# Two token mixers rebuilt: one placed between weight slabs, the other run as one stream of sixteen heads

## Chip, cores and metric

One core of one Trainium2 chip runs the whole program in one launch. The metric is device time in microseconds (us) from the first to the last instruction, with what lies around it; lower is better.

## What is computed

The input is 256 tokens of 1024 fp32 values (two tiles of 128 tokens, t = 0 and 1). A first block of two layers comes first and is not touched. The second block is two layers, each a feed-forward, a mixer and a feed-forward. Its mixers are what this case is about:

```python
# even layer
proj = rmsnorm(x, ev_norm[i]) @ ev_w_in[i]            # 1024 -> 2560: u, v, q, k, v_b, 512 wide each
u, v = jnp.split(jax.nn.gelu(a_uv), 2, axis=-1)
out_a = mixer_gmlp(u, v, ev_sgu_norm[i], ev_w_s[i], ev_b_s[i])
out_b = mixer_diff(...)   # 4 heads, each softmax(q0 k0) - lam * softmax(q1 k1), rotary q and k
mix = jnp.concatenate([out_a, out_b], axis=-1) @ ev_w_out[i]
# odd layer
proj = rmsnorm(x, od_norm[i]) @ od_w_in[i]            # 1024 -> c_q 256, c_kv 128, k_pe 32, gq 512, gk 128, gv 128
q = (rmsnorm(c_q, od_cq_norm[i]) @ od_w_uq[i])        # 8 heads of 96
kv = (rmsnorm(c_kv, od_ckv_norm[i]) @ od_w_ukv[i])    # 8 heads of 64 + 64
out_c = gqa_attention(q, k, v_c)                      # "MLA": 8 heads, normed and partly rotated
out_d = gqa_attention(qd, kd, vd)                     # "GQA": 8 query heads on 2 key heads, axial rotary
mix = jnp.concatenate([out_c, out_d], axis=-1) @ od_w_out[i]
```

## The kernel before

Every engine runs its own list of instructions in the order in which the Python code issues them. There is no scheduler: an instruction waits for its semaphores, and all behind it on that engine wait with it.

**Weights.** A weight matrix is read in units of 128 x 1024 fp32 (512 KB). SyncE loads a unit into one of 12 `raw` buffers. ScalarE (ACT) rounds it into `hi` (line 313), VectorE (DVE) computes the rest `lo = raw - hi` (line 315), both in a ring of six (`SPL`). TensorE (PE) then makes three matmuls where one would do (`passes`, line 336): hi x left_hi, lo x left_hi, hi x left_lo. `split_to` and `split_ahead` issue the splits up to a distance ahead of use; they stand in the same queues of ACT and DVE as everything else. A slab of 512 output columns is four units and, over both tiles, 48 matmuls.

**Slabs.** `slab` does tile 0 through all four units and then tile 1. `slab_by_unit` does both tiles unit by unit, and calls `hook(j)` after each unit: what the hook issues stands between the units in every engine's queue. The mixers of the first block are built that way already. The two mixers of the second block use `project`: whole slabs with `slab`, and after some of them a block of other work (`after={...}`): norms over q and k together (`group_norm`), rotary (`rope`), transposes (`turn_heads`). Only when all slabs are through does `attention` run, head by head: scores (line 1281), exponentials, transposes of the probabilities (line 1327), values (line 1345); in the even mixer with two maps per head and their difference on DVE. Then both halves of the result are normed and turned together (`turn_to_aT`, line 762), and `project_out` multiplies by the output weights, 96 matmuls. In the odd mixer the eight GQA heads come first, with norms and rotary of the MLA keys and queries between heads 0 to 4 (`between=[...]`), then the MLA heads.

Matmuls in plain fp32 (scores, values) stand in the trace as two records each. `L102` is the line of the helper through which most ACT and DVE instructions go; they are told apart by their tiles.

## Time and profile before

| | |
|---|---|
| median of 3 runs | 2513.24 us (2509.03 to 2515.67) |
| profiled execution, its own time | 2508.19 us |
| its span | 2506.9 us |
| mean granted TensorE clock in it | 0.953 |
| even mixer, from the first transpose of x to that of the next stage | 1628.8 to 1757.0, 128.2 us |
| odd mixer, the same | 2142.2 to 2309.4, 167.2 us |

A stage's length is read on PE, from its first transpose of x (line 794) to the next stage's. The granted clock is 1.00 at 2.4 GHz and 0.50 at 1.2 GHz. Times within the trace are counted from the start of the span.

### The profile page before, as it was taken

What the parts mean: (1) busy time and instruction counts of PE and PEld (TensorE: products, weight loads), DVE (VectorE), ACT (ScalarE), POOL (GpSimd) and SP (SyncE); (2) the same over time, 40 slices, a digit from 0 to 9 for tenths busy, and PEclk for the clock granted to TensorE, in tenths of its full rate; (3) what the DMA queues carried; (4) which work ended last, traced back from release to release, by engine and by line L of the source; (5) the groups of instructions that cost most, each with busy time, mean ns of one, the idle gap of its engine ahead of it and who ended that gap; (6) DMA issues with size and microseconds to landing.
All of it is one profiled execution on the core that took longest, in us unless ns stands there. A gap on an engine that the chain in (4) does not pass through costs nothing.

```text
span 2506.9 us, 35000 instructions
## 1 busy us (share of the span) xinstructions
PE 2332.2 (93%) x10641; PEld 1910.1 (76%) x10641; DVE 1750.0 (70%) x2301; ACT 1401.3 (56%) x2042; POOL 42.5 (2%) x69
## 2 busy tenths in 40 slices
PE   6999998995899999999999799997999999779998
PEld 5777887774788888888888588775887788657887
DVE  4877776755799998998999755586555555665554
ACT  4545443543777778778777554463544544534543
POOL 1000110000000000000000000000000000000000
PEclk8999998996999999999999899997999999859999
DMA  8855884732799999999999655542565555302651
GB/s 295 294 168 191 294 303 168 283 113 69 252 366 352 352 366 352 358 363 352 360 358 366 238 185 188 180 147 64 189 196 185 163 190 162 129 25 68 198 187 51
DMA packets 411196, 571.47 MB, mean 228 GB/s; under 512 B 28103, under 2 KB 324465, under 8 KB 410962
## 3 DMA queue, kind: packets, MB, share of 16 engines
q1 hardware_dynamic: 401200, 543.13, 64.8%
q0 software_dynamic: 6960, 23.79, 3.1%
q10 hardware_dynamic: 2930, 3.22, 0.4%
q8 instruction: 56, 0.92, 0.2%
q14 instruction: 50, 0.41, 0.0%
HBM read 568.98 MB, written 1.05 MB: 227 GB/s over the span
## 4 chain that ended last, share of the span: by engine, by line
PE 84%; DVE 9%; ACT 4%; issue 1%; DMA 1%; SPq 1%; ACTq 0%; DVEq 0%
PE bank L336 73%; DVE lo L315 2%; DVE small L102 1%; ACT xn L102 1%; DVE proj L102 1%; PE bank L524 1%; DVE xn L102 1%; PE bank L2025 1%; PE bank L1281 1%; PE bank L1345 1%; PE bank L2077 1%; PE bank L794 1%; DVE rope_tmp L102 1%; SPq L262 1%; PE bank L2133 1%
## 5 line engine op out<-in xcount | busy, mean ns | idle before, releaser
L315 DVE TENSOR_TENSOR lo<-raw,hi 128x1024 fp32r<-128x1024 f32 x997 | 1176.1, 1221 | 189.8 <-ACT hi L313 175.1
L313 ACT ACTIVATE hi<-raw 128x1024 fp32r<-128x1024 f32 x997 | 1003.4, 1054 | 180.7 <-PE bank L336 172.4
L336 PE MATMUL bank<-hi,aT_hi 128*128 128x512 f32 x2032 | 817.9, 403 | 18.4 <-DVE aT_lo L102 12.1
L336 PE MATMUL bank<-hi,aT_lo 128*128 128x512 f32 x2032 | 794.7, 391 | 0.0
L336 PE MATMUL bank<-lo,aT_hi 128*128 128x512 f32 x2032 | 793.1, 390 | 0.0
L336 PEld LDWEIGHTS bank<-hi,aT_hi 128*128 128x128 f32 x2032 | 384.7, 189 | 100.8 <-issue 12.6
L336 PEld LDWEIGHTS bank<-hi,aT_lo 128*128 128x128 f32 x2032 | 383.6, 189 | 81.7
L336 PEld LDWEIGHTS bank<-lo,aT_hi 128*128 128x128 f32 x2032 | 385.3, 190 | 77.0 <-issue 3.6
L336 PE MATMUL bank<-hi,hidT_hi 128*128 128x512 f32 x792 | 312.6, 395 | 6.6 <-DVE hidT_lo L534 5.6
L336 PE MATMUL bank<-lo,hidT_hi 128*128 128x512 f32 x792 | 311.1, 393 | 0.0
L336 PE MATMUL bank<-hi,hidT_lo 128*128 128x512 f32 x792 | 310.9, 393 | 0.0
L336 PEld LDWEIGHTS bank<-hi,hidT_hi 128*128 128x128 f32 x792 | 150.4, 190 | 38.8 <-DVE hidT_lo L534 6.6
L336 PEld LDWEIGHTS bank<-hi,hidT_lo 128*128 128x128 f32 x792 | 150.5, 190 | 31.9
L336 PEld LDWEIGHTS bank<-lo,hidT_hi 128*128 128x128 f32 x792 | 150.6, 190 | 31.0
L513 DVE SCALAR_TENSOR_TENSOR hid<-silu_g,r_keep,bank 128x256 f32<-128x256 f32 x88 | 41.8, 475 | 159.8 <-ACT silu_g L503 159.8
L503 ACT ACTIVATE silu_g<-bank,r_keep 128x256 f32<-128x256 f32 x88 | 41.5, 471 | 181.2 <-PE bank L336 181.1
L532 ACT ACTIVATE hidT_hi<-bank 128x512 fp32r<-128x512 f32 x55 | 32.9, 598 | 182.6 <-PE bank L524 182.6
L534 DVE TENSOR_TENSOR hidT_lo<-bank,hidT_hi 128x512 fp32r<-128x512 f32 x55 | 38.0, 691 | 134.5 <-ACT hidT_hi L532 134.5
L2013 ACT ACTIVATE silu_g<-bank 128x256 f32<-128x256 f32 x88 | 33.8, 385 | 111.1 <-PE bank L336 111.1
L102 ACT ACTIVATE probs<-bank,small 128x128 f32<-128x128 f32 (+1 forms) x64 | 28.0, 443 | 60.9 <-DVE small L102 60.9
L2031 ACT ACTIVATE hidT_hi<-bank 128x256 fp32r<-128x256 f32 x88 | 33.9, 386 | 50.3 <-PE bank L2025 50.3
L1013 DVE SCALAR_TENSOR_TENSOR acc_sum<-ada_slot,c_cols,acc_sum 128x512 f32<-128x512 f32 x70 | 52.5, 751 | 7.9 <-DMA ada_slot<-ada_w 5.7
(260 smaller groups left out, 1678.9 us busy)
## 6 DMA issues: line engine op xcount, KB each, us to landing
raw<-moe_w_gate SPq DMA_DIRECT2D x352, 256.0 KB
raw<-moe_w_up SPq DMA_DIRECT2D x352, 256.0 KB
raw<-moe_w_down SPq DMA_DIRECT2D x176, 512.0 KB
raw<-ffn_w_gu SPq DMA_DIRECT2D x352, 256.0 KB
raw<-ffn_w_down SPq DMA_DIRECT2D x110, 512.0 KB
raw<-ada_w SPq DMA_DIRECT2D x56, 512.0 KB
raw<-w_in SPq DMA_DIRECT2D x56, 512.0 KB
ada_slot<-ada_w POOLq DMA_DIRECT2D x40, 512.0 KB, 6.2
```

What stands on the lines that cost most here:

```text
L102: return self.did(op(*args, **kw))
L262: sp.dma_start(dst(raw[slot]), src).then_inc(raw_full[slot], 32 // len(parts))
L313: act.activation(hi[u % SPL][:, :], raw[r % RAW][:, :], ACTF.Copy).then_inc(hi_done, 1)
L315: dve.tensor_tensor(lo[u % SPL][:, :], raw[r % RAW][:, :], hi[u % SPL][:, :].bitcast(F32), ALU.subtract).then_inc(lo_done, 1)
L336: ins = pe.matmul(bank, left[a], right[b], start=first and n == 0, stop=last and n == 2)
L503: act.activation(silu_g[:, t, :], psum[t][:, 0:STEP_F], ACTF.Silu, scale=scale(t) if scale else 1.0).then_inc(ffn["ev"].silu, 1)
L513: ins = dve.scalar_tensor_tensor(out=hid[:, t, :], in0=silu_g[:, t, :], scalar=weight(t), in1=up, op0=ALU.mult, op1=ALU.mult)
L532: act.activation(hidT[0][:, :], psum[2][:, :], ACTF.Copy).then_inc(ffn["ev"].hi, 1)
L534: dve.tensor_tensor(hidT[1][:, :], psum[2][:, :], hidT[0][:, :].bitcast(F32), ALU.subtract).then_inc(ffn["ev"].lo, 1)
L1013: ins = dve.scalar_tensor_tensor(out=acc[:, :], in0=src, scalar=c, in1=acc[:, :], op0=ALU.mult, op1=ALU.add)
L2013: act.activation(silu_g[:, g % 2, :], psum[g % 2][:, 0:STEP_F], ACTF.Silu).then_inc(ev.silu, 1)
L2031: act.activation(hidT[0][:, 0:S], psum[2][:, 0:S], ACTF.Copy).then_inc(ev.hi, 1)
```

## The change

Both mixers are rewritten; nothing else in the program differs but `out_loads` and `out_second`, which they now share with the first block. Lines after the start of the program shift by 5 to 30.

**Even.** Slabs come in the order k, q, v, u, v_b; k with `slab`, the others with `slab_by_unit`, whose hook is `slot(n)`: norms and rotary of k and q, then the four difference heads in slots 11 to 16 (`diff_heads`), the gMLP mixing in 15 to 17, the values product and its norm in 20 and 22, between the units of the output product (`out_first`, `out_second`). The query's norm is no longer multiplied in; it is the scale of the exponentials. The gains are multiplied into the rotary tables first. All evacuations of projection banks go to ACT.

**Odd.** Slabs come as gq, gk with gv, and the codes. Heads 0 to 7 are GQA, 8 to 15 MLA, in one stream (`free_heads`), which begins inside the codes' slab; the low-rank products, `whole_k`, `whole_q` and the turns of the MLA keys and queries stand between the heads. The copy of the turned probabilities (probsT) moves from DVE to ACT. The half of the output product that needs GQA alone is spread in four pieces over the heads' end (`out_piece`), and the rest is `out_second`. A new matmul of one column, in `gain_column`, turns the product of two gains into a column.

```diff
+    w_s = over("w_s", [P, 8, P], at_proj, 4 * 2560)
+    w_sT = over("w_sT", [P, 8, P], at_proj, 4 * (3584 + 2560))
+    weights_T = over("weights_T", [P, 4, NT * S], at_probs)
...
-    def out_second(left, marks, gate, between):
+    def out_second(left, marks, between=lambda: None, gate=None):
 
 
         u = st["use"]
         split_to(u + 4)
-        PE.need(*marks)
         for i in range(4):
+            PE.need(*marks[0:2 * (i + 1)])
             pe.wait_ge(lo_done, split_end(u + i))
             ins = out_unit(u, i, 0, left, False, True)
         mark0 = PE.did(ins)
...
-        project(io["ev_w_in_2"][0], [(c * SLAB, SLAB) for c in (2, 3, 1, 0, 4)], turned, scale=True,
-                func=lambda c: ACTF.Gelu_apprx_tanh if c < 1024 else None,
-                after={0: turn_w_s, 1: norm_qk, 2: rotate_qk, 3: norm_v})
...
-        pv = attention(4, P, lambda h, mp, t: qkT[64 * mp:64 * mp + 64, h, t * P:(t + 1) * P],
-                       lambda h, mp: qkT[64 * mp:64 * mp + 64, 4 + h, :],
-                       lambda h, kc: proj[:, kc, 2048 + h * P:2048 + (h + 1) * P], 64 ** -0.5, None,
-                       [*t8, *m, a], pair=lam[:, 0:1])
...
+        def scores(h):
+            for mp in range(2):
+                i, b, n = 2 * (h % 2) + mp, 4 + mp, 2 * h + mp
+                nm = nmax[:, i * NT:(i + 1) * NT]
+                e = probs_d[:, i, :].rearrange("p (t s) -> p t s", t=NT)
+                PE.need(*bank_mark[b], *(marks() if h == 0 else ()))
+                for t in range(NT):
+                    ins = pe.matmul(psum[b][:, t * S:(t + 1) * S], qkT[64 * mp:64 * mp + 64, h, t * P:(t + 1) * P],
+                                    qkT[64 * mp:64 * mp + 64, 4 + h, :], start=True, stop=True)
+                ins.then_inc(scored, 1)
+                sc = psum[b][:, :].rearrange("p (t s) -> p t s", t=NT)
+                dve.wait_ge(scored, n + 1)
+                if h >= 2:
+                    dve.wait_ge(exps, n - 3)
+                m = DVE.did(dve.tensor_reduce(nm, sc, AX.X, ALU.max, negate=True))
+                DVE.need(m)
+                dve.tensor_tensor(nm, nm, r_of[:, :, n], ALU.mult).then_inc(maxed, 1)
+                act.wait_ge(maxed, n + 1)
+                if h >= 2:
+                    act.wait_ge(turned_heads, h - 1)
+                for t in range(NT):
...
+        def subtract(h):
+
+
+            c = cut_by[:, (h % 2) * NT:(h % 2 + 1) * NT]
+            dve.wait_ge(exps, 2 * h + 2)
+            a = DVE.did(dve.reciprocal(c, rs_of[:, :, 2 * h + 1]))
...
+        def slot(n):
+
+
+            if n == 3:
+                chain["k"] = sums(K, 0, [turned["r"]])
+                rotated[K] = rotate(K, k_tabs, [])
+            if n == 4:
+                r, a = rstd_of(chain["k"][0], 64, NT * 8, [chain["k"][1]])
+                chain["kn"] = [times(K, r, [a, *rotated[K]])]
+                turn_w_s()
+                sub = tiny(1)
+                chain["sub"] = sub, DVE.run([], dve.tensor_scalar, sub, col("ev_sub_norm_2", 0), 1.0 - lam_init, None, ALU.mult)
+            if n == 7:
+                chain["q"] = sums(Q, SLAB, [])
+                chain["kT"] = turn_pairs(lambda t, j: proj[:, t, K * SLAB + j * P:K * SLAB + (j + 1) * P], (4, 5), chain["kn"], 4, 1.0)
+                rotated[Q] = rotate(Q, q_tabs, rotated[K])
+            if n == 9:
+                r, a = rstd_of(chain["q"][0], 64, NT * 8, [chain["q"][1]])
+                chain["r_q"] = r
+                chain["q_mark"] = DVE.run([a], dve.tensor_scalar, r, r, 64 ** -0.5, None, ALU.mult)
...
+                DVE.need(chain["q_mark"], *lam_mark)
+                chain["heads"] = diff_heads(lambda h, kc: proj[:, kc, VB * SLAB + h * P:VB * SLAB + (h + 1) * P], r, chain["lam"],
+                                            lambda: [*chain["kT"], *chain["qT"]])
+            if 11 <= n < 17:
+                chain["heads"][0](n - 11)
+            if n == 12:
...
+            if n == 15:
+                mix()
+            if n in (16, 17):
+                gate_mix(n - 16)
+            if n == 18:
+                chain["aT"] = turn_half(lambda t, k: xn[:, t, k * P:(k + 1) * P], (4, 5), chain["a"], lambda k: 1.0, oaT)
+            if n == 20:
+                chain["pv"] = chain["heads"][1]((1, 3), of(VB))
+                norm_values((1, 3), chain["heads"][2])
+            if n == 22:
+                sub, a = chain["sub"]
+                chain["bT"] = turn_half(lambda t, k: xn[:, t, SLAB + k * P:SLAB + (k + 1) * P], (0, 2), [*chain["b"], a],
+                                        lambda k: sub, aT, 4)
+
+        slab(SLAB, evacuate(K), turned)
+        k_tabs, q_tabs = rope_tables(0, "ev_k_norm_2"), rope_tables(1, "ev_q_norm_2")
+        split_ahead()
+        slot(3)
+        for s, c in ((1, Q), (2, V), (3, U), (4, VB)):
+            slab_by_unit(SLAB, evacuate(c), ((2 * s) % 3, (2 * s + 1) % 3), lambda j: slot(4 * s + j))
+        out_first(oaT, chain["aT"], lambda i: slot(20 + i))
+        out_second([a[:, 4:8, :] for a in aT], chain["bT"])
...
+        def scores(i):
+            b, e, nm = banks(i), probs[:, i % 2, :].rearrange("p (t s) -> p t s", t=NT), nmax[:, (i % 2) * NT:(i % 2 + 1) * NT]
+            PE.need(*bank_mark[b], *marks(i))
+            for t in range(NT):
+                ins = pe.matmul(psum[b][:, t * S:(t + 1) * S], q(i, t), k(i), start=True, stop=True)
+            ins.then_inc(scored, 1)
+            sc, r_i = psum[b][:, :].rearrange("p (t s) -> p t s", t=NT), r(i)
+            dve.wait_ge(scored, i + 1)
+            if i >= 2:
+                dve.wait_ge(exps, i - 1)
+            m = DVE.did(dve.tensor_reduce(nm, sc, AX.X, ALU.max, negate=True))
+            DVE.need(m)
+            dve.tensor_tensor(nm, nm, r_i, ALU.mult).then_inc(maxed, 1)
+            act.wait_ge(maxed, i + 1)
+            if i >= 2:
+                act.wait_ge(turned_heads, i - 1)
+            for t in range(NT):
...
+        def turn(i, b=7):
+            e = probs[:, i % 2, :]
+            PE.need(*bank_mark[b])
+            pe.wait_ge(exps, i + 1)
+            for kc in range(NT):
+                for t in range(NT):
+                    ins = pe.transpose(psum[b][:, kc * S + t * P:kc * S + (t + 1) * P],
+                                       e[:, t * S + kc * P:t * S + (kc + 1) * P], ident)
+            ins.then_inc(turned_heads, 1)
+            act.wait_ge(turned_heads, i + 1)
+            if i >= 2:
+                act.wait_ge(valued, i - 1)
+            act.activation(probsT[:, i % 2, :], psum[b][:, :], ACTF.Copy).then_inc(kept, 1)
...
+        def values(i):
+            PE.need(*(() if i % 8 else (*bank_mark[2], *bank_mark[3])))
+            pe.wait_ge(kept, i + 1)
...
-        project(io["od_w_in_2"][0], [(CQ, GQ - CQ), (GQ, GK - GQ), (GK, UQ - GK)], turned_x, scale=True,
-                after={0: norm_codes, 1: behind_gq, 2: lambda: norm_gqa(8, 10, "od_gqa_k_norm_2", m[4:6])})
-        project(io["od_w_uq_2"][0], [(0, SLAB), (SLAB, 256)], {"marks": [turned, turned]}, kd=2, at=UQ, left=codesT)
...
+        def gain_column():
+
+
+            v = free[:, 768:864]
+            a = DVE.run([], dve.tensor_tensor, v[:, 0:64], row("od_mla_q_norm_2")[:, 0:64], row("od_mla_k_norm_2")[:, 0:64], ALU.mult)
+            b = DVE.run([], dve.memset, v[:, 64:96], 1.0)
+            PE.need(a, b, *bank_mark[5])
+            mk = PE.did(pe.matmul(psum[5][0:96, 0:1], v[0:1, :], ones[:, 0:1], start=True, stop=True))
+            gc = tiny(1)
+            mk = DVE.run([mk], dve.tensor_copy, gc[0:96, :], psum[5][0:96, 0:1])
+            bank_mark[5] = (mk,)
+            c["gain"] = gc[0:96, :], [mk]
+
+        def slot(n):
+
+
+            if n == 3:
+                c["q_sum"] = sums_of(8, 64, lambda t: xn[:, t, 0:SLAB], lambda t: proj[:, t, GQ:GK], [*of("gq"), turned["r"]])
+                c["rq"] = rotate_gqa(GQ, 8, gq_tabs, 0, [*of("gq"), *c["q_sum"][1]])
+                gain_column()
+            if n == 5:
+                c["gqa_r"] = scaled_rstd(c["q_sum"][0], 64, 8, c["q_sum"][1], 64 ** -0.5)
+            if n == 7:
+                c["k_sum"] = sums_of(2, 64, lambda t: xn[:, t, SLAB:SLAB + P], lambda t: proj[:, t, GK:GK + P], of("gk"))
+                c["rk"] = rotate_gqa(GK, 2, gk_tabs, 0, [*of("gk"), *c["k_sum"][1], *c["rq"]])
+            if n == 8:
+                c["qT"] = turn_pairs(lambda t, j: proj[:, t, GQ + j * P:GQ + (j + 1) * P], (4, 6), c["rq"], 8, 1.0)
+                r, a = rstd_of(c["k_sum"][0], 64, NT * 2, c["k_sum"][1])
+                v = proj[:, :, GK:GK + P].rearrange("p t (n d) -> p t n d", n=2)
+                rb = r.rearrange("p (t n) -> p t n", t=NT).unsqueeze(3).to_broadcast([P, NT, 2, 64])
+                c["k"] = [DVE.run([a, *c["rk"]], dve.tensor_tensor, v, v, rb, ALU.mult)]
+            if n == 10:
+                turn_k()
+                scores(0)
+            if n == 11:
+                scores(1)
+                code_squares()
+
...
+        slab(SLAB, evacuate("gq", lambda t: proj[:, t, GQ:GK].rearrange("p (c r d) -> p r c d", c=4, r=2),
+                            lambda b: b.rearrange("p (r c d) -> p r c d", r=2, c=4)), turned)
...
+        split_ahead()
+        slot(3)
+        slab_by_unit(256, evacuate("gk", lambda t: proj[:, t, GK:UQ]), (2, 0), lambda j: slot(4 + j))
+        slab_by_unit(GQ, evacuate("codes", lambda t: proj[:, t, CQ:GQ]), (1, 2), lambda j: slot(8 + j))
+        turn(0)
+        scores(2)
+        turn_codes()
+        rotate_kpe()
+        values(0)
+        turn(1)
+        scores(3)
+        code_rstd()
...
+        scores(4)
+        project_ukv()
+        whole_k(0)
+        values(2)
...
+        turn(4)
+        scores(6)
+        project_uq(1)
+        whole_q(0)
+        values(4)
+        turn(5)
+        scores(7)
...
+        q_dst = lambda j: mla_qT[j // 4][0:96, j % 4:j % 4 + 2, :]
+        c["mla_qT"] = turn_mla(lambda t, j: qv[:, t, j, :], (0, 2), q_dst, (0, 5), c["qv"], c["gain"])
+        values(6)
+        turn(7)
+        c["mla_qT"] += turn_mla(lambda t, j: qv[:, t, j, :], (4, 6), q_dst, (1, 5), c["qv"], c["gain"])
+        scores(8)
+        values(7)
+        o_d = finish(0, lambda t: xn[:, t, 0:SLAB], c["q_sum"][1])
+        scores(9)
+        c["dT"] = turn_half(lambda t, k: xn[:, t, k * P:(k + 1) * P], (5, 4), [*o_d, *c["q_ss"][1]], lambda k: 1.0, aT, 4)
+        turn(8)
+        scores(10)
+        for i in range(11, 16):
+            values(i - 3)
+            turn(i - 2)
+            scores(i)
+            if i in (11, 13):
+                out_piece(i // 2 - 5)
+        values(13)
+        turn(14)
+        values(14)
+        turn(15)
+        values(15)
+        o_c = finish(8, lambda t: xn[:, t, SLAB:], c["k_ss"][1])
+        out_piece(2)
+        out_piece(3)
+        cT_marks = turn_half(lambda t, k: xn[:, t, SLAB + k * P:SLAB + (k + 1) * P], (0, 1), o_c, lambda k: 1.0, aT, 0)
+        out_second([a[:, 0:4, :] for a in aT], cT_marks)
 
```

What moves on the queues, at three places. On PE in the even mixer, before: the end of the last input slab (line 336), the gMLP mixing, and then all heads (1281 scores, 1327 turns, 1345 values):

```order
6407 L336 MATMUL bank<-hi,aT_lo 128x512
6408 L1673 MATMUL bank<-proj,w_sT 128x128 x8
6409 L1281 MATMUL bank<-qkT 128x256 x8
6410 L1327 MATMUL bank<-tables_sb,probs_d 128x128 x4
6411 L1281 MATMUL bank<-qkT 128x256 x4
6412 L1327 MATMUL bank<-tables_sb,probs_d 128x128 x4
6413 L1345 MATMUL bank<-proj,probsT 128x128 x4
```

And after, at slot 15, where 1463 is the turn of head 2's probabilities, 1576 the mixing and 341 the next unit of the last slab:

```order
6366 L341 MATMUL bank<-hi,aT_lo 128x512
6367 L1463 MATMUL bank<-tables_sb,probs_d 128x128 x4
6368 L1576 MATMUL bank<-proj,w_sT 128x128 x8
6369 L341 MATMUL bank<-hi,aT_hi 128x512
6370 L341 MATMUL bank<-lo,aT_hi 128x512
```

Heads and mixing now stand between units of slabs. On DVE in the odd mixer after the change, at the end of the first slab: splits, the gained tables, the squares' sums, the rotary of the eight GQA queries (gqa_tmp), then the two instructions of `gain_column`:

```order
1490 L320 TENSOR_TENSOR lo<-raw,hi 128x1024 x4
1491 L102 TENSOR_TENSOR tables_sb<-tables_sb,rows 128x64 x8
1492 L102 TENSOR_TENSOR tables_sb<-tables_sb,rows 128x32 x8
1493 L320 TENSOR_TENSOR lo<-raw,hi 128x1024 x2
1494 L102 TENSOR_REDUCE small<-xn 128x8 x2
1495 L102 TENSOR_TENSOR gqa_tmp<-proj,tables_sb 128x256 x4
1496 L102 TENSOR_TENSOR proj<-gqa_tmp 128x16x16 x2
1497 L102 TENSOR_TENSOR gqa_tmp<-proj,tables_sb 128x256 x4
1498 L102 TENSOR_TENSOR proj<-gqa_tmp 128x16x16 x2
1499 L102 TENSOR_TENSOR tables_sb<-rows 128x64
1500 L102 MEMSET tables_sb 128x32
1501 L102 COPY small<-bank 96x1
```

On PE the one-column matmul (line 1962) waits for rows 1499 and 1500 and stands between the first slab's last matmul and the second slab's first:

```order
7054 L341 MATMUL bank<-hi,aT_lo 128x512
7055 L1962 MATMUL bank<-ones,tables_sb 96x1
7056 L341 MATMUL bank<-hi,aT_hi 128x256
```

Nothing stood between two slabs there before. On PE in the odd stream after the change, heads (1681 scores, 1705 turn, 1719 values) with the first low-rank product behind them:

```order
7159 L1719 MATMUL bank<-proj,probsT 128x64 x4
7160 L1705 MATMUL bank<-tables_sb,probs 128x128 x4
7161 L1681 MATMUL bank<-qkT 128x256 x2
7162 L1719 MATMUL bank<-proj,probsT 128x64 x4
7163 L1705 MATMUL bank<-tables_sb,probs 128x128 x4
7164 L1681 MATMUL bank<-qkT 128x256 x2
7165 L341 MATMUL bank<-hi,codesT_hi 128x512
```

Before, all low-rank products stood ahead of the first head, and scores ahead of turn and values within a round.

## Rows read from the trace of the kernel before

**Rows 1.** The page: busy us by engine, share of the span, instructions.

```profile
PE 2332.2 (93%) x10641; PEld 1910.1 (76%) x10641; DVE 1750.0 (70%) x2301; ACT 1401.3 (56%) x2042; POOL 42.5 (2%) x69
```

**Rows 2.** The two mixers: length, busy PE, PEld, DVE, ACT, POOL; clock, DMA.

```profile
1628.80:1757.00 128.20, 106.84 (x490) 87.85 (x489) 90.59 (x170) 61.62 (x113) 0.00 (x0) 0.88 0.34 108
2142.20:2309.40 167.20, 128.89 (x615) 106.60 (x613) 106.76 (x231) 71.11 (x161) 0.00 (x0) 0.78 0.20 65
```

**Rows 3.** PE's waits, even mixer and then odd: us, times, longest.

```profile
PE bank L1327 <- DVE probs_d L102: 7.2, 4, 4.4
...
PE bank L336 <- issue: 11.0, 1, 11.0
PE bank L1345 <- DVE probsT L102: 10.7, 2, 5.8
```

**Rows 4.** The chain of waits, PE alone: start, us, what, matmuls.

```profile
1735.17 21.78 PE bank L336 x96
2270.71 0.84 PE bank L1345 x8
2271.55 0.92 PE bank L1281 x4
2272.47 0.44 PE bank L1327 x4
```

**Rows 5.** Instructions of PE in order of time: pace at 256 and 416 columns.

```profile
2172.48 0.28 PE L336 MATMUL bank<-hi,aT_hi 128*128 128x256 f32 x1
2172.60 0.28 PE L336 MATMUL bank<-lo,aT_hi 128*128 128x256 f32 x1
2154.01 0.35 PE L336 MATMUL bank<-lo,aT_hi 128*128 128x416 f32 x1
2154.20 0.35 PE L336 MATMUL bank<-hi,aT_lo 128*128 128x416 f32 x1
```

**Rows 6.** DVE in order of time, and by group (count, busy, mean ns).

```profile
1670.63 2.49 DVE L102 TENSOR_TENSOR rope_tmp<-proj,tables_sb 128x512 f32<-128x512 f32 x4
1682.97 1.21 DVE L102 TENSOR_REDUCE small<-xn 128x16 f32<-128x1024 f32 x1
1695.82 0.35 DVE L102 TENSOR_TENSOR xn<-rows 128x64 f32<-128x64 f32 x2
L102 DVE TENSOR_TENSOR rope_tmp<-proj,tables_sb 128x256 f32<-128x256 f32 (+3 forms) x80 | 23.7, 358 | 0.6
L315 DVE TENSOR_TENSOR lo<-raw,hi 128x1024 fp32r<-128x1024 f32 x28 | 32.4, 1218 | 5.1 <-ACT hi L313 5.1
L102 DVE TENSOR_REDUCE small<-bank 128x2 f32<-128x512 f32 x16 | 11.0, 688 | 13.6 <-PE bank L1281 13.6
```

**Rows 7.** ACT in the odd mixer, by group: the splits.

```profile
L313 ACT ACTIVATE hi<-raw 128x1024 fp32r<-128x1024 f32 x23 | 23.2, 1057 | 11.2 <-PE bank L336 11.2
```

**Rows 8.** ACT in order of time: a copy; one head's exponentials; squares, table, root.

```profile
2261.61 0.59 ACT L102 ACTIVATE qkT<-bank 96x512 f32<-96x512 f32 x1 [0.28 <-PE bank L1227]
2268.91 0.47 ACT L102 ACTIVATE probs<-bank,small 128x256 f32<-128x256 f32 x1 [1.69 <-DVE small L102]
2269.73 0.20 ACT L102 ACTIVATION_READ_ACCUMULATOR probs<-bank,small 128x1 f32 x1
...
1727.12 1.09 ACT L102 ACTIVATE xn<-bank 128x512 f32<-128x512 f32 x2 [7.38 <-PE bank L1345]
1728.22 1.28 ACT L102 ACT_TABLE_LOAD   x1
1729.52 0.21 ACT L102 ACTIVATE small<-small 128x8 f32<-128x8 f32 x1
```

**Rows 9.** PE in single microseconds: busy, clock.

```profile
2249.00:2250.00 1.00, 1.00 (x3) 0.50 0.00 0
2257.00:2258.00 1.00, 0.84 (x4) 0.54 0.00 0
2261.00:2262.00 1.00, 1.00 (x12) 1.00 0.00 0
```

More of the change, by code:

```diff
@@ L1624, in between @@
             close_accs(bank=1)
-        out_second([a[:, 4:8, :] for a in aT], chain["T"], 0, between)
+        out_second([a[:, 4:8, :] for a in aT], chain["T"], between, 0)
         if layer:
@@ new lines, in of, with rope_tables @@
+        def of(c):
+            return [m[c, t] for t in range(NT)]
+        def rope_tables(i, gain):
+            g = row(gain).rearrange("p (z d) -> p z d", z=2).unsqueeze(2).to_broadcast([P, 2, NT, 32])
+            views, marks = [], []
+            for z, name in enumerate(("diff_cos", "diff_sin")):
+                v = free[:, 256 * i + 128 * z:256 * i + 128 * (z + 1)].rearrange("p (z t d) -> p z t d", z=2, t=NT)
+                marks.append(DVE.run([], dve.tensor_tensor, v, tab2(name, 32).unsqueeze(1).to_broadcast([P, 2, NT, 32]), g, ALU.mult))
+                views.append(v)
+            return views, marks
@@ L1699, in even_mixer @@
[L1699 to L1702 removed]
+            chain["w_sT"] = [ACT.run([a], act.activation, w_sT[:, 4 * i:4 * i + 4, :].rearrange("p g j -> p (g j)"),
+                                     psum[6 + i][:, :], ACTF.Copy) for i in range(2)]
@@ new lines, in turn_w_s, with lambdas @@
+            bank_mark[6], bank_mark[7] = ((v,) for v in chain["w_sT"])
+        def lambdas():
+            lam, pr = tiny(2), free[:, 512:640]
+            for i in range(2):
+                a = DVE.run([], dve.tensor_tensor, pr[:, 64 * i:64 * (i + 1)], row(f"ev_lam_q{i + 1}_2"),
+                            row(f"ev_lam_k{i + 1}_2"), ALU.mult)
+            a = DVE.run([a], dve.reduce_sum, lam, pr.rearrange("p (i d) -> p i d", i=2), axis=AX.X)
+            a = ACT.run([a], act.activation, lam, lam, ACTF.Exp)
+            a = DVE.run([a], dve.tensor_tensor, lam[:, 0:1], lam[:, 1:2], lam[:, 0:1], ALU.subtract)
+            lam_mark.append(DVE.run([a], dve.tensor_scalar, lam[:, 0:1], lam[:, 0:1], lam_init, None, ALU.subtract))
+            return lam[:, 0:1]
@@ new lines, in gained @@
+        def gained(at, angles, gain, width, parts):
+            d = width // (2 * parts)
+            g = gain.rearrange("p (a z d) -> p a z d", a=parts, z=2)
+            views = {}
+            for i, name in enumerate(angles):
+                for z in range(2):
+                    n = NT * parts * d
+                    v = free[:, at + (2 * i + z) * n:at + (2 * i + z + 1) * n].rearrange("p (t a d) -> p t a d", t=NT, a=parts)
+                    x = table(name).rearrange("p (t a d) -> p t a d", t=NT, a=parts)
+                    views[i, z] = v
+                    c["tables"] = DVE.run([], dve.tensor_tensor, v, x, g[:, :, z, :].unsqueeze(1).to_broadcast([P, NT, parts, d]), ALU.mult)
+            return views
```

711 lines of the change are left out of this document (375 added, 336 removed).

## The prediction

> **What bounds the kernel now.** I read the page first: TensorE (PE) is busy 93% of the span, so only the places where it isn't can give much [rows 1]. Then the two mixers alone. The even one lasts 128.2 us with PE busy 106.8 at a mean clock of 0.88. The odd one lasts 167.2 us with PE busy 128.9 at 0.78 [rows 2]. The reader is to see two losses: 21.4 and 38.3 us in which PE does nothing, and busy time that is itself stretched because the clock is at its lower level. PE's waits name the causes: the difference heads' probabilities on DVE (7.2 us), eleven us ahead of the low-rank products, put down to "issue" but spent while DVE rotates the GQA heads, and 10.7 us for copies of the turned probabilities queued on DVE behind the MLA norms [rows 3]. DVE and ACT are busy 90.6 and 61.6 us of 128, 106.8 and 71.1 of 167 [rows 2]. None is full over a mixer; they take turns. So I sum PE's work at full clock, as the floor of each mixer, and then look for the waits of the new order.
>
> **The floor.** A matmul of 512 columns goes at 21.78/96 = 0.227 us [rows 4], one of 416 at 0.19 and one of 256 at 0.12, the distance of neighbouring starts [rows 5]. A turn of 128 x 128 costs 0.44/4 = 0.11; a head's two score matmuls 0.92, its four value matmuls of 64 columns 0.84 [rows 4].
> Even: 28 units are 336 matmuls, 76.5 us. 16 turns of x, 8 of the mixing weights, 16 of q and k, 16 of the heads and 16 of the result are 72, 7.9 us. Eight pairs of scores, 7.4. Sixteen value matmuls and eight mixing ones cost about a row's 0.21 each, 5.1. Together 97 us.
> Odd: 168 matmuls of 512 columns 38.2, 48 of 416 at 0.19 9.1, 60 of 256 7.2, 64 turns 7.0, and sixteen heads of 0.92 + 0.44 + 0.84 = 2.2, 35.2. Together 97 us (96.7).
> The change removes none of this, so it can give at most 31 us in the even and 70 us in the odd mixer.
>
> **Even mixer after.** A slot is a unit of 2.73 us on PE, and with a head's scores (1.85) and turn (0.44) 5.0 us. DVE has in it a split of 1.22, two maxima of 0.69, the two scalings, and the subtraction, some 1.5 by the nearest rows: 4.3 us [rows 6]. In slot 13 come the norm of v, 1.2 for its sum and twice 1.2 for the products. The exponentials take ACT 1.0 per map [rows 8], the split 1.06 [rows 7]. So both fit, barely. The places where I expect PE to wait are these:
> - Slot 9 turns q. After the first slab DVE has k's sum 1.2 and rotary (four products 2.5, two sums 1.3), q's the same, k's product 1.2 and about seven splits, 20.5 us counted from the slab's end; PE gets there after six units and two groups of turns, 18.3. Wait 2.2.
> - Slots 12 to 14, by v's norm, 2. Opening, as before, about 1; the values' norm behind slot 20 has two units (5.5 us) to hide a chain of two squares (1.1), sums, a table load 1.28 and two products: 1 to 2 us.
> Sum 97 + 7 = 104. It can't be under 99 (opening and one wait), and if DVE is late in every slot of the heads, 115. I take 104: gain 24.
>
> **Odd mixer after, stage by stage.**
> A. Turns of x and the gq slab, as the even mixer opens now: 17 us.
> B. A wait that is new. The one-column matmul of `gain_column` stands on PE ahead of the second slab and needs two DVE instructions that stand behind the rotary of all GQA queries. DVE from the slab's end: the last split 1, sixteen gained tables of 0.15 to 0.17 (2.4), two splits 2.4, two sums 1.2, twelve rotary instructions of 256 elements at 0.358 (4.3), the product 0.3 [rows 6]: 11.8 us. Behind the waiting matmul all of PE stands, so no slab covers it. Bounds: 9 if the tables are through earlier, 13. The rotary itself was on the path before, as the eleven us above; it has changed place.
> C. gk slab: 5.8 at full clock, 10 at half. PE comes out of B's idle time, so I take 8, between them.
> D. Three units of the codes' slab, q's turns, k's turn and copy: 6.8 + 0.9 + 0.2 + 1.1 = 9.
> E. Heads 0 to 7, with the codes' last unit, the low-rank products and the MLA norms and turns. PE has 17.6 + 2.3 + 0.7 + 2.7 + 4.2 + 3.5 = 31 us. ACT has: 8 heads' exponentials at 1.02 (8.2) and copies at 0.59 (4.7), four splits (4.2), seven table loads (9.0), four evacuations of codes and kv, four of q (4.5), squares (5.0), three rounded codes (1.4), four MLA copies (2.4), roots 0.6: 40 us [rows 7, 8]. DVE has about 28. Here ACT is the bound, and I take 41.
> F. Heads 8 to 15. Order: values(i-3), turn(i-2), scores(i). From the copy of head i-3 to that of head i-1 run values 0.84, turn 0.44, scores 0.92, maximum 0.69, scaling 0.17, exponentials 1.02, copy 0.59, and some 0.3 between engines: 5.0 us for two heads, 2.5 each, where PE alone needs 2.2. Eight heads 20; two pieces of the output product half hidden 2.7; turning the GQA half 2; the last head's tail 2: 27.
> G. Two pieces of the output product 5.5, the turn and split of the last half with its wait 2.8, 48 matmuls 10.9: 19.
> Sum 17 + 11.8 + 8 + 9 + 41 + 27 + 19 = 133. Each engine's sum supposes that it never meets a queue that is late. For that, and for stretches of low clock in E, I add 6, between nothing and the 21 that half clock all through E costs (below). 139: gain 28.
>
> The copies moved to ACT free DVE of 16 x 0.69 = 11 us but cost nothing on DVE's side of the path; their price is in E. DMA is no term: it moves 108 and 65 GB/s in the mixers [rows 2], and the loads are the same. The next stage's opening hardly changes.
>
> Gain 24 + 28 = 52. The profiled execution took 2508.2 us for a span of 2506.9; less 52 it is 2456. The median of the runs lies 5 us above it, so 2461 for the median.
>
> **Weighed against a rule.** A table load is 1.28 us, the squares end where it starts and the root starts 0.02 after it: 1728.22 + 1.28 and then 1729.52 [rows 8]. The change has 16 of them in the two mixers where there were 11, five more, 6.4 us of ACT. The Trainium skill (ScalarE: Activation LUTs, "What ACT_TABLE_LOAD costs") says that a switch costs a drain as well, about 2.66 us together. By the row, E has 9.0 us of them; by the rule, seven would cost 18.6 and E would be near 51. I go by the row.
>
> **Rivals.** The forecast has 55%, its own range 2449 to 2474.
> 1. *The clock stays low under the GQA heads* (16%). For: in the odd mixer now it was at 0.50 in single microseconds in which PE was fully busy with heads [rows 9]. Then PE's 31 us in E are 62, 21 over the 41, of which 6 are in the sum already. The odd mixer takes 154, the gain is 24 + 13 = 37, the time 2476. With half of F at low clock as well, another 9 us, it is 2485. Against: in 2257 to 2262 PE did nothing but turns, and the clock rose from 0.54 to 1.00 [rows 9]. The skill (TensorE: Matmul & The Clock Gate, "Part 4: PE-mode transpose") says that transposes don't count as PE being busy, which speaks for this rival, as E is full of them. The row just named disagrees.
> 2. *Nothing meets* (12%): even 99, odd 17 + 10 + 6 + 9 + 40 + 25 + 18 = 125; gain 29 + 42 = 71, time 2442. With E at 39 and B at 9, 2437.
> 3. *DVE is the bound of the even heads* (9%): even 115, gain 13 + 28, time 2472. For: 4.3 of 5.0 us leaves little, and slot 13 is over.
> 4. *The drain is there* (3%): E ten us longer, time 2471.
> 5. *Slower* (4%). The wait B drops the clock, and it doesn't come back in the odd mixer. Behind B stand 97 - 13 = 84 us of PE's work; at half clock 168. The mixer takes 17 + 12 + 168 = 197, 30 more than now, less the even gain of 24: 2519. It decides from where 78 of these 84 us run at half clock (17 + 12 + 84 + 78 = 191 = 167 + 24). For: now the mixer was at 0.78. Against: every slab so far brought the clock back.
> 6. *No gain* (1%): waits of 50 us at places I don't see.
>
> **Numbers.** A measurement here tells about 0.3%, 7.5 us, from no change. Faster by more than that: forecast and rivals 1 to 4, 95%; within it 1%; slower 4%. The range reaches from the low end of rival 2, 2437, to the high end of rival 1, 2485.
>
> **What would show it.** Even mixer 104 us at a clock near 1.00, with scores between slabs. One wait of PE near 12 us between the odd mixer's first two slabs, for DVE. In heads 0 to 7 ACT nearly without idle time and PE at three quarters. Heads 8 to 15 at 2.5 us. Wrong if PE's clock in the odd mixer is below 0.85, if even heads take over 6 us a slot, or if PE doesn't stop at `gain_column`.

## The result and the profile after

The changed kernel takes 2499.15 us (median of 5 runs, 2496.25 to 2501.51), the kernel before took 2509.71 us in the same session. The ratio is 0.9953, 95% interval 0.9941 to 0.9964: faster by 10.6 us by the medians and 12 by the ratio. I had predicted 2461, with 2437 to 2485 as the range, so a gain of 52 and not of 11; 38 us are missing. The profiled execution has a span of 2497.8 us against 2506.9.

The page says that PE's work has hardly changed (compare [rows 1]); DVE has 39 us less, ACT 28 more:

```profile
PE 2328.5 (93%) x10643; PEld 1905.8 (76%) x10643; DVE 1710.6 (68%) x2226; ACT 1429.1 (57%) x2085; POOL 42.5 (2%) x69
```

These are the even mixer, the first tiles of the stage behind it, the odd mixer, and the first tiles behind that, with the columns of [rows 2]:

```profile
1629.80:1749.70 119.90, 108.04 (x489) 86.15 (x488) 75.38 (x144) 70.95 (x128) 0.00 (x0) 0.91 0.37 119
1749.70:1760.00 10.30, 6.01 (x30) 4.91 (x29) 5.82 (x12) 5.89 (x16) 0.00 (x0) 0.84 0.29 93
2139.80:2294.80 155.00, 119.96 (x615) 100.20 (x614) 76.64 (x176) 85.36 (x185) 0.00 (x0) 0.83 0.23 72
2294.80:2305.20 10.40, 6.14 (x30) 4.99 (x29) 5.81 (x12) 5.97 (x16) 0.00 (x0) 0.89 0.29 89
```

The even mixer gained 8.3 us (119.9 for 128.2) where 24 was predicted, the odd one 12.2 (155.0 for 167.2) where 28 was. And each opening behind a mixer, from the turns of x of tile 0 to the slab behind tile 1's, is new on the bill. The same distance took before:

```profile
1756.80:1762.30 5.50, 4.80 (x30) 4.01 (x29) 2.75 (x9) 3.49 (x12) 0.00 (x0) 1.00 0.78 270
```

So 5 us went back twice. The odd mixer by stages: A to D of the prediction, heads 0 to 7 with what stands between them (E), heads 8 to 15 (F), the output (G):

```profile
2139.79:2186.37 46.58, 30.34 (x162) 27.02 (x160) 31.53 (x85) 25.99 (x49) 0.00 (x0) 0.82 0.39 126
2186.37:2243.37 57.00, 44.49 (x206) 35.48 (x207) 25.90 (x55) 37.32 (x84) 0.00 (x0) 0.73 0.17 56
2243.37:2273.53 30.16, 26.17 (x171) 22.35 (x170) 12.77 (x27) 18.84 (x48) 0.00 (x0) 1.00 0.11 36
2273.53:2294.83 21.30, 19.00 (x82) 15.36 (x80) 6.45 (x10) 3.21 (x6) 0.00 (x0) 0.92 0.16 50
```

Predicted were 45.8, 41, 27 and 19, and 6 for what meets. Stage E alone is 16 us over. The reader is to see that none of its engines is full: PE 44.5 (and that at a clock of 0.73), ACT 37.3, DVE 25.9 of 57.0. PE's longest waits in the odd mixer, and ACT's longest in stage E (us, times, longest):

```profile
PE bank L1962 <- DVE tables_sb L102: 13.2, 1, 13.2
PE bank L1719 <- ACT probsT L1711: 8.9, 6, 3.8
PE bank L1943 <- ACT qkT L102: 6.7, 1, 6.7
...
ACT probs L1694 <- DVE small L1689: 11.8, 7, 3.9
```

L1962 is `gain_column`, the wait B that was predicted at 11.8. The last line is the one that I had not looked for: ACT's exponentials wait 11.8 us for the scaled maxima, `small`. The chain of waits through stage E shows how (start, us, what; L1687 is a maximum, L1694 the exponentials, L1943 an MLA turn):

```profile
2228.33 0.85 ACT mla_sq L102
2229.21 1.82 DVE small L102 x2
...
2231.12 1.44 DVE mla_tmp L102 x4
...
2233.03 0.42 DVE proj L102
2233.45 0.61 DVE small L1687
2234.08 0.17 DVE small L1689
2234.28 1.20 ACT probs L1694 x4
2235.48 0.49 ACT qkT L102
...
2236.01 1.09 PE bank L1943 x4
```

Head 7's maximum stands on DVE behind the sums and the rotary of the MLA queries, which wait for ACT's squares. ACT's exponentials of head 7 wait for the maximum, the copy of a turned key behind them waits too, and PE stands 6.7 us for that copy.

### The profile page after: what moved, and what is told of

Same layout as the page of the kernel before. It is cut to its first block, busy times and chain, and to the rows that moved or that the text cites. A ratio compares the mean times of both kernels' runs of the same rounds, so it can differ in the third digit from the quotient of the medians.

```text
span 2497.8 us, 34958 instructions
## 1 busy us (share of the span) xinstructions
PE 2328.5 (93%) x10643; PEld 1905.8 (76%) x10643; DVE 1710.6 (68%) x2226; ACT 1429.1 (57%) x2085; POOL 42.5 (2%) x69
## 4 chain that ended last, share of the span: by engine, by line
PE 84%; DVE 7%; ACT 6%; issue 2%; DMA 1%; SPq 1%; ACTq 0%; DVEq 0%
PE bank L341 74%; DVE lo L320 2%; ACT hi L318 1%; PE bank L529 1%; ACT xn L102 1%; PE bank L2311 1%; ACT aT_hi L102 1%; PE bank L764 1%; DVE xn L102 1%; PE bank L2363 1%; PE bank L1018 1%; PE bank L2419 1%; DVE small L102 1%; SPq L267 1%; DVE x_res L102 1%
## 5 line engine op out<-in xcount | busy, mean ns | idle before, releaser
L341 PE MATMUL bank<-hi,aT_hi 128*128 128x512 f32 (+1 forms) x2016 | 816.9, 405 | 19.3 <-DVE aT_lo L102 14.4
L341 PE MATMUL bank<-hi,aT_lo 128*128 128x512 f32 (+1 forms) x2016 | 791.9, 393 | 0.0
L341 PE MATMUL bank<-lo,aT_hi 128*128 128x512 f32 (+1 forms) x2016 | 791.1, 392 | 0.0
L341 PEld LDWEIGHTS bank<-lo,hidT_hi 128*128 128x128 f32 x792 | 150.0, 189 | 30.8
L537 ACT ACTIVATE hidT_hi<-bank 128x512 fp32r<-128x512 f32 x55 | 32.9, 598 | 183.0 <-PE bank L529 183.0
L102 ACT ACTIVATE aT_hi<-bank,cols_sb 128x128 fp32r<-128x128 f32 (+1 forms) x104 | 29.3, 391 | 57.9 <-PE bank L764 57.9
```

The costliest lines, as they stand in the source:

```text
L102: return self.did(op(*args, **kw))
L341: ins = pe.matmul(bank, left[a], right[b], start=first and n == 0, stop=last and n == 2)
L537: act.activation(hidT[0][:, :], psum[2][:, :], ACTF.Copy).then_inc(ffn["ev"].hi, 1)
```

## The experiments

Ratios are to the kernel before on the same chip; the changed kernel's is 0.9953. Where a gain is given "by the ratios", it is the difference to that, in us; each is uncertain by 4 to 6 us. A profile is one execution: "in the profiles" means its time from the even mixer's first turn to the end, 868.0 us in the changed kernel.

**Each mixer alone.**

```diff
 even_only:  even_mixer() of after, odd_mixer() of before with its helpers
 odd_only:   odd_mixer() of after, even_mixer() of before with its helpers
```

> The changed even mixer with the odd mixer of before. Theory A (each mixer is shorter by what its own stretch shows, and 5 us of each gain is given back in the first tiles of the next stage): the even stretch is near 120 us against 128.2, the stretch after it 10.3 against 5.5, the whole about 3.4 us (0.14%) under before. Theory B (the loss lies in the odd mixer alone, and the even one yields what was predicted): 20 us under before or more.

> The changed odd mixer with the even mixer of before. Theory A: the odd stretch is near 155 us against 167.2, the stretch after it 10.4 against 5.4, the whole about 7 us (0.28%) under before, and this and the run with the even mixer alone add up to the whole change's 10.6 us. Theory B (the two changes disturb each other, for example through the clock): the two alone add up to clearly more than both together.

Measured 0.9973 (0.9963 to 0.9983) and 0.9951 (0.9932 to 0.9970). Each stretch is what it is in the whole change:

```profile
1628.10:1747.50 119.40, 105.39 (x489) 83.87 (x488) 75.37 (x144) 70.95 (x128) 0.00 (x0) 0.94 0.37 119
```

```profile
2138.40:2293.30 154.90, 119.83 (x616) 100.10 (x615) 76.64 (x176) 85.29 (x185) 0.00 (x0) 0.83 0.23 72
```

From the even mixer's first turn to the end the profiles give 878.3 us before, 874.6, 871.3, and 868.0 with both: 3.7 + 7.0 against 10.3. The ratios add up to more, 0.76% against 0.47%, a difference of 0.29 that is uncertain by some 0.25. I go by the stretches: by them the mixers don't disturb each other, and both fell short.

**The openings.**

```diff
     for half in range(2):
         bank_mark[4 + half] = gated_add(0, half, psum[4 + half][:, :], mark0, gate)
+    if gate is None:
+        split_to(u + 8)
```

> The changed kernel, with the two splits of weight units that now stand between the next stage's first and second tile on VectorE and ScalarE put ahead of that stage's first tile, in both mixers. Theory A (these two splits hold back the two adds of x of tile 1, and so its turns): each opening goes from 10.3 back to near 5.5 us, the whole is 8 to 10 us under the changed kernel, near 2490. Rival (the openings are long because the output projection now ends with tile 1's matmuls of both halves, so that x is late whatever the order): the openings stay at 9 to 10 us, the whole changes by less than 2 us.

Measured 0.9899 (0.9878 to 0.9920): 14 us under the changed kernel, and at least 5. DVE in the first opening, after and here:

```profile
1750.78 2.16 DVE L102 SCALAR_TENSOR_TENSOR aT_lo<-bank,cols_sb,aT_hi 128x128 fp32r<-128x128 f32 x8 [4.91 <-ACT aT_hi L102]
1754.32 2.36 DVE L320 TENSOR_TENSOR lo<-raw,hi 128x1024 fp32r<-128x1024 f32 x2 [1.38 <-ACT hi L318]
1756.59 1.41 DVE L102 SCALAR_TENSOR_TENSOR x_res<-bank,x_res 128x512 f32<-128x512 f32 x2
```

```profile
1755.77 2.16 DVE L102 SCALAR_TENSOR_TENSOR aT_lo<-bank,cols_sb,aT_hi 128x128 fp32r<-128x128 f32 x8 [1.22 <-ACT aT_hi L102]
1757.85 1.40 DVE L102 SCALAR_TENSOR_TENSOR x_res<-bank,x_res 128x512 f32<-128x512 f32 x2
```

In the changed kernel the output product issues no splits of its own for the next slab, so `normed_plain` issues two between the tiles, and the adds of x of tile 1, for which PE waits 3.6 us, come behind them. With the splits ahead PE's turns of tile 1 follow after 4.6 us, as before, and not after 8.4. Shown. From the even mixer's end to the odd one's start are now 385.4 us for 390.1, and from the odd one's end to the end of the span 197.7 for 203.0, so 10 us together; the rest of the 14 is within the interval. The profiled execution gained 6.2 us in all, as its odd mixer took 158.6 us for 155.0 (E 58.4, and G, where the two splits now stand, 23.6). It was the slowest of the six, at 2497.7 us.

**The gain row.**

```diff
 e2_gain:    n == 3: DVE part of gain_column();  n == 9: its matmul and copy
 e6_gain_r:  the same, and in slot 3
+            c["gqa_r"] = scaled_rstd(c["q_sum"][0], 64, 8, c["q_sum"][1], 64 ** -0.5)
             c["rq"] = rotate_gqa(GQ, 8, gq_tabs, 0, [*of("gq"), *c["q_sum"][1]])
...
-            if n == 5:
-                c["gqa_r"] = scaled_rstd(c["q_sum"][0], 64, 8, c["q_sum"][1], 64 ** -0.5)
```

> The changed kernel, with the one-column matmul that turns the gain row put six units later (behind the turns of the grouped queries), its row still built where it was. Theory A (the 13.2 us wait for it is what PE loses between the first and the second slab, since the matmuls behind it had what they need): PE's wait of 13.2 us is gone, the gk slab follows at once at a higher clock; the turns of q, which need the rotary sums on VectorE, wait a part of it instead: 5 to 9 us under the changed kernel. Rival (PE only waits later, for the same VectorE work ahead of the q turns): the wait moves to the q turns at its full length, the whole changes by less than 2 us.

> The changed kernel with the gain row's matmul later, as in the run before, and the root of the grouped queries' norm ahead of their rotary sums on VectorE instead of behind them, so that ScalarE doesn't wait with its next evacuation. Theory A (the 13.2 us that PE waited for the gain row passed on to an 11.3 us wait for the evacuation of the gk slab, since the root waits behind the rotary; with both out of the way PE has the gk slab and the first unit of codes to do meanwhile): the longest PE wait in the odd mixer's first 45 us is under 3 us, the whole 8 to 13 us under the changed kernel. Rival (the rotary itself, ready 8 us after the gq slab, still holds PE through the turns of q): a wait of 4 us or more at these turns, the whole less than 6 us under it.

Measured 0.9935 (0.9918 to 0.9952) and 0.9922 (0.9908 to 0.9937). PE's longest wait ahead of the heads, in the one and in the other:

```profile
PE bank L341 <- ACT proj L102: 11.3, 1, 11.3
```

```profile
PE bank L341 <- ACT proj L102: 6.2, 1, 6.2
```

The wait of 13.2 became one of 11.3: ACT's evacuation of gk stands behind the root of q's norm, whose DVE step stands behind the rotary. The truth lies nearer to the rival: 4 us by the ratios. With the root ahead, stages A to D take 39.7 us for 46.6, and the whole is 8 us less by the ratios. The wait is then 6.2, since the root waits for the sums, where theory A had under 3. Of the 13 us that were waited, 7 could be had.

**Two waits of stage E, and its clock.**

```diff
 e3_heads:   code_squares() behind turn(0);  whole_q(0) behind the turns of the MLA keys
 e5_fill, in values(0), ahead of the wait for the copy of the turned exponentials:
+    pe.wait_ge(lo_done, split_end(st["use"]))
+    w = unit(st["use"])
+    for n in range(16):
+        pe.matmul(psum[2][:, :], aT[0][:, n % 8, 0:P], w[0][:, n % 2, :], start=True, stop=True)
```

> The changed kernel with two pieces of VectorE and ScalarE work of the odd mixer's first eight heads put later: the six squares of the codes behind the copy of head 0's turned exponentials, and the squares, sums and rotary of the MLA queries behind the turns of its keys. Theory A (the stretch of heads 0 to 7 is long because PE stands still twice, 3.8 us for probsT and 6.7 us for a key turn, and runs at 0.50 of its clock for some 30 of 57 us behind these waits; ScalarE's 38 us are not its bound): both waits are gone or under 1.5 us, the stretch falls from 57.5 to 45 to 50 us, the whole 8 to 12 us under the changed kernel. Rival B (ScalarE is the bound with 38 to 40 us of work and small waits between): the waits come back elsewhere in the same stretch, which stays over 54 us.

> The changed kernel with 16 more matmuls of 512 columns (3.5 us at the full clock) on PE, just ahead of the values of head 0 of the odd mixer, where PE stands still for 3.8 us; their results are overwritten. They touch no other engine. Theory A (the low clock behind that idle time costs several us of the stretch of heads 0 to 7): the clock stays at 1.00 in the 15 us behind, the whole is 3 to 7 us under the changed kernel although PE has more to do. Rival B (the stretch is bound by ScalarE and VectorE, the clock costs nothing): the same time as the changed kernel within 1 us, the waits on ScalarE longer by what PE saves.

Measured 0.9918 (0.9903 to 0.9933) and 0.9947 (0.9932 to 0.9962). In e3_heads the waits of 3.8 and 6.7 are gone, but others of 2.1 and 3.7 came, and stage E is 54.2 us for 57.0, not the 45 to 50 of theory A. F and G were 1.7 and 1.3 us longer, so that the profile shows no gain at all (868.1 us); it is the slowest of six executions. The whole is 9 us less by the ratios, as theory A had it, but where these lie its profile doesn't show. The extra matmuls of e5_fill did what they should to the clock: it was 1.00 from 2199 to 2209 us, where the changed kernel has 0.50 behind its wait, and 0.80 for 0.73 over the stretch. They gained nothing there, and 2 us in the whole by the ratios, which is within their uncertainty; the stretch took 58.6 us:

```profile
2188.87:2247.51 58.64, 45.81 (x223) 36.86 (x224) 25.64 (x55) 37.29 (x84) 0.00 (x0) 0.80 0.18 55
```

Faster PE waited for ACT instead (3.5 at a projection, 7.1 at the key turn), and behind the first of these the clock fell to 0.50. So the low clock alone isn't what makes stage E long. That theory fell; the chain through DVE and ACT was what remained to try.

**The maxima.**

```diff
-            dve.wait_ge(scored, i + 1)
-            if i >= 2:
-                dve.wait_ge(exps, i - 1)
-            m = DVE.did(dve.tensor_reduce(nm, sc, AX.X, ALU.max, negate=True))
-            DVE.need(m)
-            dve.tensor_tensor(nm, nm, r_i, ALU.mult).then_inc(maxed, 1)
-            act.wait_ge(maxed, i + 1)
+            act.wait_ge(scored, i + 1)
...
-                ins = act.activation(e[:, t, :], sc[:, t, :], ACTF.Exp, bias=nm[:, t:t + 1], scale=r_i[:, t:t + 1],
+                ins = act.activation(e[:, t, :], sc[:, t, :], ACTF.Exp, scale=eps_col[:, :],
```

> The changed kernel, where the odd mixer's sixteen heads leave out their maxima on VectorE: ScalarE takes the exponentials of the scores (times a small constant, without a bias) as soon as PE has them. The output is not the reference's. Theory A (heads 0 to 7 are bound by a chain that goes back and forth between VectorE's maximum, queued behind norm sums and rotary, and ScalarE's exponentials, not by any engine's total): ScalarE's 11.8 us of waits for VectorE's small tile in this stretch are gone, the stretch falls from 57.0 to 44 to 49 us, heads 8 to 15 stay near 30, the whole is 9 to 14 us under the changed kernel. Rival B (PE's low clock binds these heads): the stretch stays over 54 us, since PE has the same matmuls at a clock near 0.7.

> The same for the even mixer's eight maps alone: maxima left out, exponentials of scores times a small constant. The output is not the reference's. Theory A (the even mixer's heads wait on the same kind of chain): the even stretch falls from 119.9 to 113 to 116 us, PE's waits for probs_d mostly gone. Rival (the even stretch is long because of clock drops that its first waits start, at 1658 and 1668, ahead of any head): it stays over 118 us.

Measured 0.9878 (0.9862 to 0.9893) and 0.9863 (0.9848 to 0.9879): 19 and 23 us under the changed kernel by the ratios, 16 and 10 in the profiles from the even mixer's start to the end. The odd mixer, its stage E, and the even mixer of the other run:

```profile
2141.00:2281.80 140.80, 114.93 (x616) 97.19 (x615) 63.84 (x144) 82.60 (x185) 0.00 (x0) 0.88 0.25 79
2187.59:2234.07 46.48, 41.23 (x207) 33.47 (x208) 19.54 (x39) 35.84 (x84) 0.00 (x0) 0.82 0.21 69
```

```profile
1628.20:1737.00 108.80, 100.67 (x489) 81.06 (x488) 69.38 (x128) 69.36 (x128) 0.00 (x0) 0.97 0.41 131
```

Stage E fell from 57.0 to 46.5 us, the even mixer from 119.9 to 108.8. The clock, which was left alone, rose by itself, 0.73 to 0.82 and 0.91 to 0.97. Theory A is shown in stage E: the maxima are 0.8 us each by their rows, 6.4 us for eight heads, and cost 10.5. Of these, 7.3 are idle time of PE and 3.3 busy time that the clock had stretched. In the even mixer more came than its 113 to 116, and the clock had the larger part: PE's idle time fell by 3.7 us, its busy time from 108.0 to 100.7 for the same matmuls. Its longest waits in the changed kernel were these two, scores that wait for earlier exponentials and a turn that waits for a difference; without the maxima they are 0.8 and 1.9 us:

```profile
PE bank L1421 <- ACT probs_d L1435: 3.1, 2, 1.8
PE bank L1463 <- DVE probs_d L1453: 2.9, 1, 2.9
```

**ScalarE's total.**

```diff
 e10_roots:  ACTF.Sqrt -> ACTF.Identity in three norms of stage E (no table loads between exponentials)
 e14_copy:
-            act.wait_ge(turned_heads, i + 1)
+            dve.wait_ge(turned_heads, i + 1)
             if i >= 2:
-                act.wait_ge(valued, i - 1)
-            act.activation(probsT[:, i % 2, :], psum[b][:, :], ACTF.Copy).then_inc(kept, 1)
+                dve.wait_ge(valued, i - 1)
+            dve.tensor_copy(probsT[:, i % 2, :], psum[b][:, :]).then_inc(kept, 1)
```

> The changed kernel, where the three roots that the odd mixer takes between exponentials (codes, MLA keys, MLA queries) are plain copies on ScalarE, so that six table loads of 1.28 us are gone. The output is not the reference's. Theory A (the loads lie on the back-and-forth chain between ScalarE and VectorE): 4 to 7 us off the stretch of heads 0 to 7, and off the whole. Rival (ScalarE, busy 37 us of 57, takes the loads in its idle time): under 2 us.

> The changed kernel, correct, with the odd mixer's sixteen copies of turned exponentials (0.58 us each on ScalarE) on VectorE. If ScalarE's total work bound heads 0 to 7, as the prediction put it (5 us per head with 3.9 of heads' work on ScalarE), the stretch would fall by 8 times 0.58, so 4.6 us, and heads 8 to 15 by as much. Theory A (a chain through both queues binds, and VectorE has the longer delays): the copies wait behind norm sums and rotary, the stretch grows from 57.0 by 0 to 6 us; the whole is the same or slower than the changed kernel.

Measured 0.9936 (0.9922 to 0.9950) and 0.9956 (0.9940 to 0.9971). Without the loads ACT is busy 30.9 us in stage E for 37.3, and the stretch takes 56.5 for 57.0; the whole is 4 us less by the ratios, no more than their uncertainty. With the copies on DVE, ACT is busy 33.3 and the stretch takes 57.8. Stage E of the one and of the other:

```profile
2184.12:2240.66 56.54, 44.18 (x207) 35.41 (x207) 25.91 (x55) 30.87 (x79) 0.00 (x0) 0.73 0.18 57
```

```profile
2185.93:2243.77 57.84, 43.42 (x207) 34.73 (x207) 30.78 (x63) 33.27 (x76) 0.00 (x0) 0.76 0.18 55
```

With the copies on DVE, PE waits in the odd mixer:

```profile
PE bank L1719 <- DVE probsT L1711: 15.4, 9, 4.4
```

So taking 4 to 6 us off ACT gives stage E nothing. ACT's total is not its bound, which the prediction had said it was. DVE's isn't either: it went from 25.9 to 30.8 us and the stretch grew by 0.8. Heads 8 to 15, where the prediction had the copy on the chain, grew from 30.2 to 32.9.

**The moves of order together.**

```diff
 e7_all:    e1_open + e6_gain_r + e3_heads
 e11_best:  the same with the root of the grouped queries in slot 9
```

> All of the moves together: the two splits ahead of the next stage, gain row and root, the codes' squares, the MLA queries' sums. Theory A (each wait is its own loss): the sum of the single gains over the changed kernel, 25 to 33 us, so 2465 to 2475. Rival (they share one bound, ScalarE's work in the odd mixer): 12 to 18 us, 2481 to 2487.

> All correct moves together, as in the last run of the call before, but with the grouped queries' root behind the evacuation of gk on ScalarE and behind the rotary on VectorE, since ahead of the rotary it made that evacuation wait 4 us for the sums. The 6.3 us PE wait ahead of the codes slab should be gone, a wait of 2 to 4 us at the turns of q remain: 2 to 4 us under that run, so 2479 to 2483, if the clock gives nothing back.

Measured 0.9888 (0.9871 to 0.9904) and 0.9872 (0.9858 to 0.9886): medians 2483.7 and 2482.3 us, 16 to 20 under the changed kernel, so theory A's 25 to 33 did not come. The rival's 12 to 18 did, though ACT's work, which it gave as the reason, is not the bound of stage E. e11_best, which leaves nothing out, beats both kernels. Where the rest went is seen in its stage E:

```profile
2173.77:2230.22 56.45, 47.51 (x207) 37.66 (x207) 25.18 (x55) 37.09 (x84) 0.00 (x0) 0.69 0.16 52
```

PE idles 8.9 us there and not 12.5, yet it is busy longer, 47.5 us for 44.5, at a clock of 0.69.

**The causes taken out together.**

```diff
 e12_account:  e1_open + maxima left out in both mixers
 e13_floor:    e12_account + the other moves of order
```

> The changed kernel with the three causes found so far taken out together: the splits ahead of the next stage, and no maxima in either mixer (output not the reference's). Theory A (they are separate and together make up what is missing): 9 + 14 + 11 us, 33 to 36 us under the changed kernel, so 2463 to 2467, near the 2461 that was predicted for it; the even stretch 109, the odd one 141 and each opening near 5.5 us. Rival (they overlap, the clock gives a part back): 2470 or more.

> The same with the correct moves too (gain row, root, codes' squares, MLA queries' sums). Theory A (the waits ahead of the heads are a loss of their own): another 5 to 8 us, 2456 to 2461. Rival (behind a shorter wait PE runs longer at the low clock): under 2 us more.

Measured 0.9798 (0.9780 to 0.9817), median 2460.9 us, and 0.9796 (0.9773 to 0.9819), 2461.95. The mixers and openings of the first:

```profile
1627.60:1734.90 107.30, 99.30 (x489) 79.89 (x488) 71.84 (x130) 71.48 (x130) 0.00 (x0) 0.98 0.43 135
1734.90:1741.10 6.20, 5.49 (x32) 4.45 (x31) 3.45 (x10) 4.08 (x14) 0.00 (x0) 1.00 0.48 160
2118.70:2256.20 137.50, 110.38 (x615) 93.64 (x614) 66.22 (x146) 84.41 (x187) 0.00 (x0) 0.91 0.27 82
```

The three causes together are 38 to 39 us, as much as the prediction missed. By the ratios of the single runs they would be 14 + 19 + 23 = 56, by their profiles 6 + 16 + 10 = 33, and here 39 and 42: that they add up is shown no better than that. And this kernel does less than the one that was predicted. Its 24 maxima, 18 us of DVE by the two pages (1710.6 and 1692.4), stood in the prediction's sums: F was put at 27 us with them and takes 28.0 without. That 2461 is met shows where the time lies, not that the stages were rightly priced.

The moves of order on top gave nothing: they shorten A to D by 6.5 us, but stage E was then 48.7 us at a clock of 0.82 and not 43.2 at 0.92. Stage E of the one and of the other:

```profile
2165.26:2208.47 43.21, 36.69 (x206) 29.89 (x207) 19.46 (x39) 35.52 (x84) 0.00 (x0) 0.92 0.25 74
```

```profile
2166.72:2215.40 48.68, 41.54 (x207) 33.35 (x208) 18.90 (x39) 35.76 (x84) 0.00 (x0) 0.82 0.19 61
```

## Why the prediction was wrong

- **"The next stage's opening hardly changes"** failed, a term put at nothing. It rests on no row. The split of weights is a queue like any other, and the change moved who issues it: 5 us in each of two places. The order of DVE's instructions would have shown it.
- **Stage E, "Here ACT is the bound, and I take 41"**, failed and is the largest term, 16 us. The totals were nearly right (ACT 40 predicted and 37.3 measured, with six of the seven table loads in it; DVE 28 and 25.9). But ACT, which was to be almost without idle time, idled 20 us. Four and more hand-overs per head, scores, maximum, exponentials, turn, copy, go through in-order queues that also hold norm sums, rotary and splits. Without the maxima the stretch is 46.5 or 43.2; if ACT's total had been the bound, leaving them out would have changed little. The 6 us for queues that meet were for all stages and should have been 16 for this one, 22 for all.
- **Even mixer, "97 + 7"**: the floor held, the waits didn't. It took 119.9. I compared DVE's 4.3 us with a slot's 5.0 and let it pass. Waits of PE came to 12 us and the clock to 11 (busy 108.0 for 97). Without the maxima it takes 108.8 and 107.3, so they account for 11 of the 16 us over 104 in the one run, and most of these 11 are clock. What set off the rest isn't shown. Rival 3 gave 115 for this case; it was right that DVE matters there, though by its place in the chain, not by being full.
- **Stages A to D** held as a sum, 46.6 for 45.8, in part by luck: A took 13.9 us for 17, while B, C and D took 13.2, 9.0 and 10.5 for 11.8, 8 and 9. The new wait B came where it was foreseen, with DVE as the engine named. The clock behind it was 0.50 from 2169 to 2173 us and 1.00 from 2174 on, with nothing but the slab on PE. **F and G** came to 30.2 and 21.3 for 27 and 19; without the maxima to 28.0 and 19.7.
- **Rival 1** gave the odd mixer 154 us, and it took 155.0; the prediction's own sign of being wrong, a clock below 0.85 there, was met with 0.83. But e5_fill and e8_nomax_odd show the low clock in stage E as companion of the chain's waits more than as cause. It becomes a cost of its own once the chain is short: e12_account and e13_floor differ by 5.5 us in stage E, of which PE's idle time is 0.6 (6.5 and 7.1) and its busy time, for the same matmuls, 4.9 (36.7 and 41.5). Why the clock was lower in the second I can't say.
- **The table load**: the row's 1.28 us stands. Five loads fewer in stage E took 6.4 us off ACT. The Trainium skill (ScalarE: Activation LUTs, "What ACT_TABLE_LOAD costs") puts a drain beside each; these runs show no sign of one, and without the loads the stretch was 0.5 us shorter. Rival 4 is out.
- **A slip in a sum**: rival 2's "With E at 39 and B at 9" takes 1 us off each, so it gives 2440 and not 2437, and the range should have begun there. It changes nothing in what failed.

## What to carry to other kernels

For a stretch where three engines pass small pieces around, write out one piece's way through the queues, with everything that stands ahead of each step on each engine, and price that; totals per engine are only its floor. Where a change removes code that issued look-ahead work, ask who issues it now and ahead of what. A wait taken off PE is worth its length only if PE's next piece is ready and PE doesn't then run at a lower clock: here 13 us of waiting was worth 7 in its stages and nothing once the rest was gone.
